# The last attention's modulation chunks, taken on VectorE in the first feed-forward instead of on TensorE in the attention

### What does this kernel compute?

```python
c_act = jax.nn.silu(c)                                   # (1, 1024)
for layer in range(2):
    mod = c_act @ ada_w[layer] + ada_b[layer]            # ada_w[layer]: (1024, 6144)
    shift1, scale1, gate1, shift2, scale2, gate2 = jnp.split(mod[:, None, :], 6, axis=-1)
    h = rms_norm_2(x, norm_mix[layer]) * (1.0 + scale1) + shift1
    y = mixer(h)                                         # layer 1: stick-breaking attention
    x = x + gate1 * y
    h = rms_norm_2(x, norm_mlp[layer]) * (1.0 + scale2) + shift2
    x = x + gate2 * (jnp.square(jax.nn.relu(h @ mlp_w1[layer])) @ mlp_w2[layer])

def stick_breaking_attention(q, k, v):                   # 16 heads of 64; q and k are normed
    z = jnp.einsum('bhqd,bhkd->bhqk', qb, kb) * scale    # per block of 128 queries
    log_beta = jax.nn.log_sigmoid(z)
    log_one_minus = jnp.where(mask, log_beta - z, 0.0)
    later = lax.cumsum(log_one_minus, axis=3, reverse=True) - log_one_minus
    w = jnp.where(mask, jnp.exp(log_beta + later), 0.0)
    return jnp.einsum('bhqk,bhkd->bhqd', w, vb)
```

### Which lines change?

- The 16 chunks leave the weight stream. In the first feed-forward SyncE loads them into a buffer of two chunks of their own, `late_in`, between the feed-forward's loads, and VectorE takes them between its own work, five in each of the first three quarters and one in the last: one multiply and three multiply-adds per chunk (`mod_take_dve`), summing `silu(c)` times the rows into eight panels of 128 partitions x 512.
- In the queries/keys/values phase eight products with a column of ones in a zero matrix 32 wide (`mod_select_pe`) sum each panel over its 128 partitions into a row of its own, spread over the four groups of one bank; the copy, the fold, the bias, the turn, the store and the gate rows' load, which stood behind the attention's units, follow there.
- In the attention's units no chunk is multiplied. The first two units get 3 and 5 products of the identity with itself (`keep_busy`), the others none.
- Two of the four copies of the turned keys stay in the queries/keys/values phase; the other two follow the splits of the attention's units 0 and 1.
- VectorE's and SyncE's loops over the quarters of the first feed-forward are unrolled.

```diff
@@ -482,7 +482,7 @@
...
     c_loaded = c.sem("c_loaded")
-    silu_zero = c.sem("silu_zero")
+    silu_zero = c.silu_zero = c.sem("silu_zero")
     silu_step = c.silu_step = c.sem("silu_step")
...
@@ -503,9 +503,9 @@
...
 
-    given_loaded = [c.sem(f"given_loaded{i}") for i in range(2)]
+    given_loaded = c.given_loaded = [c.sem(f"given_loaded{i}") for i in range(2)]
     c.given_taken = c.sem("given_taken")
-    given_added = c.sem("given_added")
+    given_added = c.given_added = c.sem("given_added")
     selector = c.mod_cols[:, 1, 0:PANELS - 1 + GROUP]
...
@@ -1951,6 +1951,7 @@
...
     c.first_ss = c.sb("first_ss", [P, TT], ctx=c.two)
+    c.selector = c.sb("late_selector", [P, STICK_MOD - 1 + GROUP], ctx=c.two)
     c.x_ready = c.sem("x_ready")
...
@@ -2004,7 +2005,7 @@
...
 SECOND = (("w_in_ab_2", 14), ("mod1c", PANEL * SCAN_MOD - BEFORE), ("w_out_ab_2", 4), ("mlp0", 32),
-          ("w_qkv_2", 12), ("out_c_first", 2), ("mod1b", PANEL * STICK_MOD), ("out_c_last", 2), ("mlp1", 32))
+          ("w_qkv_2", 12), ("out_c_first", 2), ("out_c_last", 2), ("mlp1", 32))
 
...
@@ -2017,8 +2018,6 @@
...
                 return ada_source(c, 1, BEFORE + k)
-            if name == "mod1b":
-                return ada_source(c, 1, SCAN_MOD * PANEL + k)
             if name in ("mlp0", "mlp1"):
...
@@ -2036,7 +2035,7 @@
...
         if k < count:
-            return k >= 0 and name in ("mod1b", "mod1c")
+            return k >= 0 and name == "mod1c"
         k -= count
@@ -2728,6 +2727,47 @@
...
 
+def mod_take_dve(c, dve, j):
+
+    if j >= PANEL * STICK_MOD:
+        return
+    p, h = j // PANEL, j % PANEL
+    dve.wait_ge(c.given_loaded[j % 2], 16 * ((GIVEN + j) // 2 + 1))
+    for k in range(CK):
+        scale, rows, total = c.silu[:, h * CK + k, PANELS - 1:PANELS], c.late_in[:, j % 2, k], c.late_sums[p]
+        if h == 0 and k == 0:
+            x = dve.tensor_scalar(total, rows, scale, None, ALU.mult)
+        else:
+            if k == 0:
+                dve.wait_ge(c.given_taken, GIVEN + j)
+            x = dve.scalar_tensor_tensor(total, rows, scale, total, ALU.mult, ALU.add)
+        if k < CK - 1:
+            linked(c, dve, x)
+    x.then_inc(c.given_taken, 1)
+
+
+def mod_take_load(c, sp, j):
+
+    if j >= PANEL * STICK_MOD:
+        return
+    if j >= 2:
+        sp.wait_ge(c.given_taken, GIVEN + j - 1)
+    sp.dma_start(c.late_in[:, j % 2], ada_source(c, 1, SCAN_MOD * PANEL + j)).then_inc(c.given_loaded[j % 2], 16)
+
+
+def mod_select_pe(c, pe, part):
+
+    pe.wait_ge(c.given_taken, GIVEN + part.chunks)
+    pe.wait_ge(c.silu_zero, 5)
+    for first in range(0, part.count, CK):
+        for g in range(CK):
+            p = first + g
+            mm = pe.matmul(c.bank[part.bank][g * GROUP:g * GROUP + GROUP, :],
+                           c.selector[:, STICK_MOD - 1 - p:STICK_MOD - 1 - p + GROUP], c.late_sums[p],
+                           start=first == 0, stop=first + CK == part.count, skip_group_check=True)
+    mm.then_inc(c.given_added, 1)
+
...
@@ -2750,6 +2790,11 @@
...
         al = c.sb(f"act_l{layer}", [P, KT, S], F32R, ctx=local)
+        if layer == 0:
+            c.late_in = c.sb("late_in", [P, 2, CK, COLS], ctx=local)
+            late = c.sb("late_sums", [P, STICK_MOD - 2, COLS], ctx=local)
+            c.late_sums = [late[:, p] for p in range(STICK_MOD - 2)] + [c.gate[:, 0, h * COLS:h * COLS + COLS]
+                                                                        for h in range(2)]
 
...
@@ -2760,14 +2805,29 @@
...
 
-            with sp.Fori(0, QUARTERS - 1) as i:
-                for j in range(LOADED, QUARTER):
-                    load(i, 0, j)
-                for j in range(LOADED):
-                    load(i, 1, j)
-            for n in range(n_chunks - QUARTER + LOADED, n_chunks + LOADED):
-                if not last_phase or n < n_chunks:
+            if last_phase:
+                with sp.Fori(0, QUARTERS - 1) as i:
+                    for j in range(LOADED, QUARTER):
+                        load(i, 0, j)
+                    for j in range(LOADED):
+                        load(i, 1, j)
+                for n in range(n_chunks - QUARTER + LOADED, n_chunks):
                     load_chunk(c, sp, W + n, (W + n) % RING, static_source(c, W + n))
+                return
+            mod_take_load(c, sp, 0)
+            mod_take_load(c, sp, 1)
+            for n in range(LOADED, n_chunks + LOADED):
+                load_chunk(c, sp, W + n, (W + n) % RING, static_source(c, W + n))
+                q, j = n // QUARTER, n % QUARTER
+                for late in {7: (2, 3), 1: (-1,), 3: (0,), 5: (1,)}.get(j, ()):
+                    mod_take_load(c, sp, 5 * q + late)
+
+        @block.gpsimd
+        def _(pool):
+            if layer == 0:
+                pool.memset(c.selector[:, :], 0.0).then_inc(c.silu_zero, 1)
+                pool.wait_ge(c.silu_zero, 4)
+                pool.memset(c.selector[:, STICK_MOD - 1:STICK_MOD], 1.0).then_inc(c.silu_zero, 1)
 
...
@@ -2808,6 +2868,9 @@
...
                     low_of(2 * p + 3)
+                    for late in ((0, 1), (2,))[p]:
+                        if not last_phase:
+                            mod_take_dve(c, dve, 5 * i + late)
                     dve.wait_ge(c.relu_ready, i * 2 + (done + p + 3))
...
@@ -2818,9 +2881,15 @@
...
-
-            with dve.Fori(0, QUARTERS - 1) as i:
-                quarter(i, True)
+                    if not last_phase and j % 2:
+                        mod_take_dve(c, dve, 5 * i + 3 + j // 9)
+
+            if last_phase:
+                with dve.Fori(0, QUARTERS - 1) as i:
+                    quarter(i, True)
+            else:
+                for i in range(QUARTERS - 1):
+                    quarter(i, True)
             quarter(QUARTERS - 1, not last_phase)
...
@@ -2878,7 +2947,7 @@
...
     normed = c.sem("head_normed")
-    qk_turned = c.sem("qk_turned")
+    qk_turned = c.qk_turned = c.sem("qk_turned")
     qk_kept = c.qk_kept = c.sem("qk_kept")
...
@@ -2895,6 +2964,7 @@
...
         squared = c.h[:, :, :].rearrange("p m n -> p (m n)")
+        part = ModPart(c, 1, SCAN_MOD, STICK_MOD, 4, c.late_sums[1][0:STICK_MOD], c.late_sums[0], "mod1b_")
 
...
@@ -2903,6 +2973,8 @@
...
             load_static(c, sp, LOADED, 2 * panels + RING)
+            sp.wait_ge(c.mod_stored, part.stored)
+            gate_load(c, sp, 1)
 
...
@@ -2920,6 +2992,11 @@
...
                     high(c, act, W + n)
+                if p == 1:
+                    act.wait_ge(c.given_added, GIVEN // PANEL + 1)
+                    mod_bias_load(c, act, part)
+                if p == 4:
+                    mod_store_act(c, act, part)
                 if p in (1, 3):
...
@@ -2929,7 +3006,7 @@
...
                     t = p // 2 - 1
-                    for b in range(4):
+                    for b in range(4 if t == 0 else 2):
                         act.wait_ge(qk_turned, 4 * t + b + 1)
...
@@ -2943,6 +3020,13 @@
...
                     low(c, dve, W + n)
+                if p == 1:
+                    dve.wait_ge(c.given_added, GIVEN // PANEL + 1)
+                    dve.tensor_copy(part.sums, c.bank[part.bank]).then_inc(c.summed, 1)
+                if p == 2:
+                    mod_bias_dve(c, dve, part)
+                if p == 3:
+                    mod_keep_dve(c, dve, part, 2)
                 dve.wait_ge(c.used, W + 2 * p + 2)
...
@@ -2980,15 +3064,22 @@
...
                 first_panel(1, h)
+            mod_select_pe(c, pe, part)
             for p in range(panels):
...
                     multiply_rows(c, pe, n, n % RING, h * CK, c.bank[p % 2 * 2:p % 2 * 2 + 2], h == 0, h == 1)
+                    if p == 3 and h == 0:
+                        mod_turn_pe(c, pe, part, 2)
+                if p == 1:
+                    mod_fold_pe(c, pe, part)
                 if p in (3, 5):
...
                     pe.wait_ge(normed, t + 1)
+                    if t == 0:
+                        pe.wait_ge(c.mod_kept, 3)
                     for k in range(KT):
...
@@ -3009,7 +3100,7 @@
...
     c.chunk += 2
-    W = c.chunk + PANEL * STICK_MOD
+    W = c.chunk
     units = SB
...
@@ -3030,8 +3121,6 @@
...
         at = c.sb("weights_t", [P, 2, 512], ctx=local)
-        mod_rows = c.sb("mod1b_rows", [STICK_MOD, COLS], ctx=local)
-        part = ModPart(c, 1, SCAN_MOD, STICK_MOD, 7, mod_rows[:, :], later[:, :, :].rearrange("p j s -> p (j s)"), "mod1b_")
 
...
@@ -3044,8 +3133,7 @@
...
         def _(sp):
-            load_static(c, sp, RING - 2, part.chunks + 2 + LOADED)
-            sp.wait_ge(c.mod_stored, part.stored)
+            load_static(c, sp, RING - 2, 2 + LOADED)
 
...
@@ -3094,8 +3182,10 @@
...
                 if u == 0:
+                    pe.wait_ge(c.qk_kept, KT // 2 + 2)
+                if u == 2:
                     pe.wait_ge(c.qk_kept, KT)
-                mod_chunk(c, pe, part, u)
+                keep_busy(c, pe, c.bank[5], (3, 5)[u] if u < 2 else 0)
                 if u >= 2:
```

(18 more changed lines are left out.)

### Where does the old version spend its time?

The page is one execution under the profiler, slowest core; times in us unless marked ns, Lnnn a source line. Parts: engine busy times, 40 slices in busy tenths (PEclk is TensorE's granted clock), DMA queues, the critical chain, the costliest instruction groups (busy, mean ns, idle before and its releaser), DMA issues. The chain is left out here.

```text
span 1845.5 us, 23790 instructions
## 1 busy us (share of the span) xinstructions
PE 1745.5 (95%) x9717; PEld 1068.1 (58%) x9718; DVE 795.6 (43%) x1107; ACT 504.0 (27%) x648; POOL 88.2 (5%) x101
## 2 busy tenths in 40 slices
PE   6999999999999989999899989899899999999999
PEld 6874774333333323333233323597799988568998
DVE  6878652212212212111121212566864467766454
ACT  4325421000010000001000000534644454555442
POOL 7400000000000000000000000202000000000000
PEclk9999999999999999999999999999999999999999
DMA  8778799999999999999999999864465545776551
GB/s 296 281 272 317 290 401 427 427 427 428 428 428 426 428 428 428 427 428 428 427 427 428 428 428 428 326 212 161 160 229 188 192 144 183 278 270 206 190 194 49
DMA packets 134512, 598.12 MB, mean 324 GB/s; under 512 B 17472, under 2 KB 17632, under 8 KB 109584
## 3 DMA queue, kind: packets, MB, share of 16 engines
q1 hardware_dynamic: 126912, 591.45, 80.9%
q10 hardware_dynamic: 6704, 3.15, 0.6%
q0 software_dynamic: 800, 2.11, 0.4%
HBM read 595.58 MB, written 1.11 MB: 323 GB/s over the span
## 5 line engine op out<-in xcount | busy, mean ns | idle before, releaser
L175 DVE TENSOR_TENSOR wl<-raw,wh 128x2048 fp32r<-128x2048 f32 x125 | 286.2, 2321 | 77.3 <-ACT wh L169 77.2
L169 ACT ACTIVATE wh<-raw 128x2048 fp32r<-128x2048 f32 x126 | 237.0, 1915 | 162.5 <-PE banks L217 102.4
L1540 DVE COPY hid<-banks 128x512 f32<-128x512 f32 x32 | 22.1, 692 | 503.2 <-PE banks L1487 503.2
L252 PE MATMUL banks<-xth,wh 128*128 128x256 f32 x800 | 225.3, 282 | 4.5 <-DVE xtl L690 3.6
L252 PE MATMUL banks<-xtl,wh 128*128 128x256 f32 x800 | 224.2, 280 | 0.0
L252 PE MATMUL banks<-xth,wl 128*128 128x256 f32 x800 | 224.1, 280 | 0.0
L1487 PE MATMUL banks<-moe_halves,xs 128*64 128x512 f32 x832 | 190.1, 602 | 10.2 <-DMA moe_halves<-in_w_exp_in 10.2
L252 PEld LDWEIGHTS banks<-xth,wh 128*128 128x128 f32 x800 | 151.1, 189 | 5.6 <-issue 4.6
L252 PEld LDWEIGHTS banks<-xth,wl 128*128 128x128 f32 x800 | 151.4, 189 | 0.0
L252 PEld LDWEIGHTS banks<-xtl,wh 128*128 128x128 f32 x800 | 150.7, 188 | 0.3
L1487 PEld LDWEIGHTS banks<-moe_halves,xs 128*64 128x64 f32 x832 | 56.9, 138 | 129.3 <-issue 103.5
(11 more groups left out here) (406 smaller groups left out, 2321.9 us busy)
## 6 DMA issues: line engine op xcount, KB each, us to landing
moe_halves<-in_w_exp_in SPq DMA_DIRECT2D x52, 2048.0 KB, 40.9
raw<-in_mlp_w SPq DMA_DIRECT2D x64, 1024.0 KB, 6.0
moe_left<-in_w_exp_in SPq DMA_DIRECT2D x26, 2048.0 KB, 38.3
raw<-in_w_exp_in SPq DMA_DIRECT2D x25, 2048.0 KB, 42.4
moe_halves<-in_w_exp_out SPq DMA_DIRECT2D x24, 2048.0 KB, 43.1
raw<-in_ada_w SPq DMA_DIRECT2D x38, 1024.0 KB, 7.4
moe_gates<-in_w_exp_in SPq DMA_DIRECT2D x13, 2048.0 KB, 40.9
raw<-in_w_exp_out SPq DMA_DIRECT2D x13, 2048.0 KB, 41.0
```

Of the source, the lines that this page charges most:

```text
L169: act.activation(c.wh[:, slot], c.raw[:, slot], ACT.Copy).then_inc(c.high_ready, 1)
L175: dve.tensor_tensor(c.wl[:, slot], c.raw[:, slot], c.wh[:, slot].bitcast(F32), ALU.subtract).then_inc(c.low_ready, 1)
L252: mm = pe.matmul(out, w[:, slot, k, cols], x[:, k0 + k, :], start=first and k == 0 and j == 0 and b % 2 == 0, stop=last and k == CK - 1 an ...
L1540: dve.tensor_copy(c.hid[:, 1, :], c.bank[hid_banks(c, par) + 1]).then_inc(it.up_kept, 1)
```

### How long did it take before?

| | |
|---|---|
| time, median of 3 runs | 1848.09 us (1846.41 to 1848.46) |
| the profiled execution's own time | 1847.31 us |
| its span | 1845.5 us |
| busy share of the span: TensorE products, VectorE, ScalarE, GpSimd | 95%, 43%, 27%, 5% |
| mean DMA rate over the span; the highest of the 40 slices | 324 GB/s; 428 GB/s |
| one modulation chunk | 1,024 KB, 7.4 us from issue to landing (median) |
| the first feed-forward, about | 1,345 to 1,515 us |
| queries, keys and values, about | 1,515 to 1,590 us |
| the units of the stick-breaking attention, about | 1,590 to 1,632 us |
| output projection up to the second feed-forward, about | 1,632 to 1,660 us |

### Did it help?

The edit hardly moved the run time (+0.40%).

The changed kernel takes 1855.08 us (median of 8 runs, 1850.99 to 1856.89), the kernel before 1846.99 us beside it; the ratio is 1.0040 with a 95% interval of 1.0030 to 1.0049. The prediction was 1842 us, about 6 us less than the 1848.09 us it started from; the change came out 8 us slower instead. The traced execution's span went from 1845.5 to 1854.5 us, and the table divides these 9.0 us by the same events in both traces.

What follows compares the result with a forecast made beforehand. The prediction took the attention's loop to be bound by chunk transfers, then their TensorE products. Gains of 8 + 1 less costs of 2 and 1 gave about 6 us off 1848.09: 1,842 us, 8 in 10 between 1,836 and 1,848.

Steps and rivals of the forecast that it cites:

- The loop is held by the chunks' transfers and then by their products; 8 us would go: Last attention's loop: chunk transfers, then their TensorE products, set the 5.01 us pair; removing them saves about 8 us.
- a guess of 0.4 us for hand-offs: Attention loop without chunks: VectorE 3.5, ScalarE 3.07, TensorE about 2.9 us; with hand-offs 3.9 us a pair, 1.1 less.
- A TensorE matmul row that is full: Attention loop: TensorE's 5.01 us a pair includes 2.14 us of chunk products, taken as the second limit.
- A VectorE gap that repeats: Attention loop: VectorE repeats every 5.01 us and idles 1.50 us, taken as a sign that the chunks hold the loop.
- The way to the other side: the clock falls: Attention loop: idle TensorE's clock falls and stays low through 21 us of products behind; about 1,854 us; slower 0.12.
- 1 us was forecast for the bias, fold and turn that had left: Behind the attention's loop, TensorE full 21.00 of 21.00 us: bias, fold and turn leaving gives only about 1 us.
- The feed-forward keeps its length: First feed-forward: five chunks a quarter add 15 us to VectorE; 38 of 45 us fits, DMA about 0.9, length unchanged.
- The queries/keys/values phase pays 3 us: Full query-key-value stage: selecting products cost 2.1 us, fold and turn moved there another 1 us.

### Why was the prediction wrong?

The main cause: the attention's loop was not held by its modulation chunks. A ring of hand-offs holds it, and the chunks lay beside the ring, in TensorE's waits. In each pair of units VectorE's low copy of an output releases the one PSUM bank for the next product with the values; behind that product TensorE issues the turn and the scores, ScalarE then copies the turned weights and forms two sigmoids, and these release VectorE's next scan, behind which the next low copy stands. At full clock the ring takes 5.02 us with the chunks and 5.02 us without them: with the chunks gone and four identity products a pair to keep TensorE's clock up, the pair took 5.02 us with TensorE waiting 0.70 us in it, and with the product in two banks by turns it fell to 4.36 us on the same work. So taking the chunks out paid next to nothing in the loop (0.9 us with the clock held), and its costs had no gain against them: 3.7 us in the feed-forward, 3.7 us in the queries/keys/values phase, and 2.4 us in the loop itself, where TensorE, emptied, was granted half the clock. The start of the attention, where two of the key copies were put behind its first splits, gave 1.0 us back. Sum, with 0.2 us that both traces differ by ahead of the change: 9.0 us of span.

Point by point:

- *The loop is held by the chunks' transfers and then by their products; 8 us would go.* This is the step that failed. The rows behind it were true (DMA share 1.04, TensorE busy 5.01 of 5.01 us, VectorE idle 1.50 us), but they showed the DMA engines and TensorE full and VectorE waiting in the same pair, and not which wait ended last. VectorE's idle time was ended by ScalarE's sigmoid in every pair, ScalarE's by TensorE's turn, and the turn was issued right behind a product that started 0.15 us after VectorE's low copy ended: a closed ring of 5.02 us that no chunk stands in, though the chunk products fitted into TensorE's waits with less than 0.1 us to spare. Adding up each engine's work (VectorE 3.5, ScalarE 3.07, TensorE 2.9 us) and a guess of 0.4 us for hand-offs gave 3.9 us; the hand-offs are in fact a series through all three engines. With the clock held by those four identity products, the loop from first scan to last weights took 37.50 us, against 38.37 before: 0.9 us gained where 8 were forecast. The 0.9 us is one pair of before that took 5.94 us, with TensorE waiting 0.79 and 0.69 us for chunks: the transfers held the loop there alone.
- *A TensorE matmul row that is full.* The Trainium skill, Perfetto Trace Analysis, section Identifying the Most-Contended Engine, says that the busy share of matmuls is not a good measure of how close a kernel is to the roofline, because pipelined instructions look smaller in the trace. How far TensorE was from that no run here shows; what they show is that its full row did not name the limit: with four identity products in place of the two chunk products "busy 5.01 of 5.01 us" became 4.32 of 5.02, and the pair did not move.
- *A VectorE gap that repeats.* The Trainium skill, Perfetto Trace Analysis, section Optimization Strategy, says that the same gap repeating on the engine that should be saturated can mean too little SBUF or PSUM for the next tile. Here that was a part of the gap, with its number: one more PSUM bank for the product with the values took the repeating gap from 1.51 to 0.84 us and the pair from 5.02 to 4.36 us.
- *The way to the other side: the clock falls.* Named, given too little weight (0.12 for slower), and right in kind: the granted clock was 0.50 from about 1608.4 to 1642.5 us, and the pairs took 5.73 us. That its figure of about 1,854 us came so near the 1855.08 us measured is in part luck, for it named no loss in the feed-forward, where 3.7 of the 9.0 us went. Its reach was mis-drawn. It did not stay low through the 21 us of products behind the loop, but came back some four us after those began, so that the stretch behind the units took 17.13 us against 17.23; it took away what the loop's end should have won there. With the clock held this stretch took 14.52 us, 2.7 us less, where 1 us was forecast for the bias, fold and turn that had left. Of the 2.7 us, 1.7 lie behind the next product with the values, where fold and turn stood; the other 1.0 lies ahead of it, where TensorE, without chunks, had come to the output projection's first products sooner. From the first scan to the first product with the gate rows the traces have 55.60 us before, 57.87 us changed, 52.02 us changed with the clock held. By the ratios to the kernel before, the changed kernel with its clock held stands at 1.0022 against 1.0040 without, some 3 us apart, with intervals that leave room for about 1 to 6. The traced execution is one of the longer ones: of the eight runs of the changed kernel the two with a mean clock of 0.994 and 0.995 took 1851.35 and 1850.99 us, the six at 0.988 to 0.991 took 1854.06 to 1856.89 us.
- *The feed-forward keeps its length.* Wrong at its head, right behind it. From the second quarter on VectorE's 37.03 of 45.00 us delayed nothing. But the first two chunks stand ahead of the first square, their loads are issued only when the feed-forward begins, and VectorE waited 4.11 us and then worked 6.0 us where it had 2.87 us to spare. TensorE then waited 2.02 us for a low part, and its clock stood at 0.50 for some 3.4 us behind that wait. In the run with four identity products a pair, which leaves the feed-forward as it is, the same head had a wait of 2.24 us and no fall of the clock, and lost 2.4 us instead of 3.7; so about 1.4 us of the 3.7 is the clock's. With the takes two places later and nothing else changed the kernel took 1848.13 us, ratio 1.0016 instead of 1.0040, and the head was back at its old length. Adding up a quarter's work could not show this; the order of the first quarter could.
- *The queries/keys/values phase pays 3 us.* Nearly right: 3.7 us, of which 2.04 us lie where the selecting products stand and 1.7 us in the two stretches behind, which hold the fold and the turn.

Left open: the two repairs, the later takes and the second bank, were not run together. Nor was the second bank tried in the kernel before; there the chunks, right behind the ring, might have kept the pair near 5 us. Why the clock fell behind one wait in the feed-forward and not behind a like one is not shown either.

### What carries over to other kernels?

When an engine, the DMA queues and the loop's period all come out equal, don't pick one: follow one turn of the loop from wait to release, engine by engine, and see whether the work to be removed stands in it; if the same offsets would remain without it, the period will too. A buffer that one engine must empty before the next product may start can make such a ring, and a second PSUM bank can show it, provided that no other engine is full: with eight identity products a pair TensorE was full at 5.14 us, and the second bank changed nothing. Work moved to an engine with room has to be placed by the first turn of its new loop, where its data may not have arrived and the slack is smaller, and not by the average turn alone.

### What did the runs show of the hardware that was not expected?

TensorE's granted clock fell to the lower level (0.50 of full speed, 1.2 GHz) in the loop. In the pair before the fall the engine's longest wait was 1.40 us; the low level then lasted about 34 us, through pairs whose products the records show as 5.1 to 5.3 us busy of 5.73, and ended in the dense products behind the loop. With four identity products added to each pair it stood at 1.00 all through. Taking work off TensorE thus made the loop slower than before, 5.73 against 5.01 us a pair, while the same transfers, added to the feed-forward at a DMA share of 0.88 with the chunks' work on VectorE (37.03 of 45.00 us busy), slowed none of its steady quarters.

At the head of the feed-forward the granted clock fell to 0.50 about 1 us behind a single wait of 2.02 us, and stayed there for some 3.4 us, amid products that otherwise ran without a break. In three of the four other traces with the same order of work it fell there too, in the fourth it stayed at 1.00 behind a wait of 2.24 us.
